# A thirteenth place for one early expert unit, the last sum ahead of a wait, and a last norm in halves

## The chip, the cores and the metric

The kernel runs on one core of one Trainium2 chip. The metric is the device time of one execution in microseconds (us). The engines are TensorE (PE, its weight loads shown as PEld), VectorE (DVE), ScalarE (ACT), GpSimd (POOL) and SyncE (SP), which here only issues DMAs.

## The reference

Two encoder layers over 256 tokens of 1024 values, all in float32:

```python
for layer in range(2):
    hn = rmsnorm(h, mix_norm_pre[layer])
    proj = hn @ w_in[layer]                        # 1024 -> 2048: pooling input, q, k, v
    mix = concat(pool_mixer(...), neighbourhood_attention(...)) @ w_out[layer]
    h = h + rmsnorm(mix, mix_norm_post[layer])
    hn = rmsnorm(h, ffn_norm_pre[layer])
    if layer == 0: f = (silu(hn @ wg) * (hn @ wu)) @ wd        # 1024 -> 4096 -> 1024
    else:          f = moe_swiglu(hn, router, w_gate, w_up, w_down)
    h = h + rmsnorm(f, ffn_norm_post[layer])
```

`moe_swiglu` takes the two best of 8 experts for each token (1024 -> 3584 -> 1024), weights their outputs by a softmax over the two logits, and adds them. With 256 tokens every expert is used, so all 8 experts' weights are read once: 352 MB of the 443 MB that the kernel moves.

## The kernel before

**Stages.** Layer 0's mixing and dense SwiGLU, then layer 1's mixing, stream their weights through a ring of three 2 MB buffers; each float32 weight is split into a high and a low part (`w_hi` by ACT, `ring_lo` by DVE) and multiplied in three passes (L743 to L745). The dense part's hidden values stand in `dhid_hi` and `dhid_lo`. Then comes the routing (L1014: logits, counts, the gather of item 0's tokens), then eight items, one for each expert, then the last norm.

**Items and units.** An item has room for 64 or 96 tokens (`ITEM_CAP`: 64, 96, 96, 64, 96, 64, 96, 64). Its weights come as 24 units of 128 x 3584 float32 (1792 KB, that is 1.835 million bytes, each): 8 units of the gate matrix, 8 of up, 8 of down. PE multiplies a unit as soon as it has landed (`landed`, L1094) and counts it in `unit_done`. The rate at which units arrive and the rate at which PE uses them are what the rest hangs on.

**Places.** Memory has 12 places (`SLOTS`) for units, one behind another from `early` on. Unit n goes to place n % 12, except that the very last goes to place 0 (`SLOT_OF`). So the load of unit n waits until unit n - 12 is done (`TAKEN`, L540 and L546). In the first item the places lie over buffers of layer 1's mixing, and SP waits for each to come free (L518 to L537): the ring buffers, `pt23`, `uT`. Place 11 lies over `h`, `gpost`, `router_sb`. Therefore `h` is first written away to the output tensor ("parked"), one half by POOL (L724, `h_parked`), one by ACT (L1300, `h1_parked`), and unit 11 waits for both (L534 to L538).

**The order of the DMAs.** All unit loads are issued by SP on one queue, in program order; SP stands at each wait, and whatever is behind it in its program waits too. POOL's and ACT's writes go through queues of their own, on the same 16 DMA engines.

**The end.** Unit 191, the last, is loaded in two pieces (L501, L502). Once the last unit of place 11 (number 179) is done, SP loads `h` back and then `gpost`, the last norm's gains (L548 to L550). In the last item PE adds what the items so far have summed (`facc`) to the output banks with identity matmuls (`sum_so_far`, L1080, between units 20 and 21 of the item), runs the rest of the down units, and adds the last item's tokens in `combine_end` (L1071, L1067), token half by token half (t = 0, 1). `last_norm` (ACT L1305, DVE L1573) then squares and sums each half on ACT, multiplies by the gains on DVE, adds to `h` on DVE, and SP writes two pieces of 512 KB (L561).

## Time and profile before

| | |
|---|---|
| median of 3 runs | 1300.39 us (1299.2 to 1303.34) |
| the profiled execution's own time | 1301.04 us |
| its span, first to last instruction | 1299.2 us |
| mean granted TensorE clock | 0.996 |
| PE busy / DVE / ACT / POOL | 97% / 31% / 22% / 8% of the span |
| moved by DMA | 443.44 MB, mean 341 GB/s |
| layer 1's mixing ends, routing begins | at about 473.6 us |
| first matmul of item 0 / last matmul of the last norm's sum | 488.6 us / 1289.6 us |

The page divides the span into 40 slices of 32.5 us. For each it gives the busy tenths of each engine and the mean rate of the DMA engines. A group of instructions of one line is given with its busy time, its mean duration, and the idle time of its engine just before it with what ended it; a wait of PE for a unit shows as "<-DMA unit<-in_moe_...". A timeline row gives start, duration, engine, line, operation, output<-inputs, the count, and in brackets the idle time before it.

### The profile page before, as it was taken

What the parts mean: (1) busy time and instruction counts of PE and PEld (TensorE: products, weight loads), DVE (VectorE), ACT (ScalarE), POOL (GpSimd) and SP (SyncE); (2) the same over time, 40 slices, a digit from 0 to 9 for tenths busy, and PEclk for the clock granted to TensorE, in tenths of its full rate; (3) what the DMA queues carried; (4) which work ended last, traced back from release to release, by engine and by line L of the source; (5) the groups of instructions that cost most, each with busy time, mean ns of one, the idle gap of its engine ahead of it and who ended that gap; (6) DMA issues with size and microseconds to landing.
All of it is one profiled execution on the core that took longest, in us unless ns stands there. A gap on an engine that the chain in (4) does not pass through costs nothing.

```text
span 1299.2 us, 30063 instructions
## 1 busy us (share of the span) xinstructions
PE 1256.6 (97%) x13899; PEld 782.8 (60%) x13899; DVE 402.9 (31%) x559; ACT 284.4 (22%) x430; POOL 108.8 (8%) x238
## 2 busy tenths in 40 slices
PE   9999999999999999999999999999999779999976
PEld 8888999999989883443453354353354244345323
DVE  6876444444576760200310040110030030031011
ACT  5666334444365740001000000001000000100101
POOL 3334300000000305500000000000000000000000
PEclk9999999999999999999999999999999999999999
DMA  9637765565563599999999999999999999999994
GB/s 302 226 113 236 235 237 185 182 238 185 190 235 130 232 376 384 425 426 424 425 425 426 426 424 424 427 425 424 427 423 425 426 425 426 424 426 425 425 425 190
DMA packets 67152, 443.44 MB, mean 341 GB/s; under 512 B 4536, under 2 KB 10816, under 8 KB 42448
## 3 DMA queue, kind: packets, MB, share of 16 engines
q1 hardware_dynamic: 64880, 433.58, 82.4%
q0 software_dynamic: 2000, 7.38, 2.0%
q8 instruction: 111, 1.82, 0.6%
q10 hardware_dynamic: 144, 0.52, 0.1%
q14 instruction: 17, 0.14, 0.0%
HBM read 439.36 MB, written 2.10 MB: 340 GB/s over the span
## 4 chain that ended last, share of the span: by engine, by line
PE 81%; DMA 13%; DVE 2%; SPq 1%; ACT 1%; issue 0%; ACTq 0%; DVEq 0%
PE psum L1101 31%; PE psum L1110 15%; PE psum L743 9%; PE psum L745 9%; PE psum L744 9%; DMA unit<-in_moe_w_up 6%; DMA unit<-in_moe_w_down 4%; DMA gpost<-in_ffn_norm_post 3%; PE psum L1043 1%; PE psum L1056 1%; PE psum L859 1%; DMA ring<-in_w_in 1%; PE psum L850 1%; SPq L391 1%; PE psum L876 1%; PE psum L772 1%
## 5 line engine op out<-in xcount | busy, mean ns | idle before, releaser
L1101 PE MATMUL psum<-unit,xT 128*32 128x448 f32 x5120 | 485.9, 539 | 13.2 <-DMA unit<-in_moe_w_up 13.2
L1101 PEld LDWEIGHTS psum<-unit,xT 128*32 128x32 f32 x5120 | 164.8, 110 | 328.4 <-issue 301.6
L1110 PE MATMUL psum<-unit,hid 128*32 128x256 f32 x4480 | 248.1, 380 | 12.2 <-DMA unit<-in_moe_w_down 10.0
L1110 PEld LDWEIGHTS psum<-unit,hid 128*32 128x32 f32 x4480 | 144.1, 110 | 113.9 <-DMA unit<-in_moe_w_down 14.1
L1793 DVE TENSOR_TENSOR hidp<-hid,psum 128x448 f32<-128x448 f32 x40 | 36.7, 918 | 521.6 <-PE psum L1101 521.6
L743 PE MATMUL psum<-hT_hi,w_hi 128*128 128x256 f32 x656 | 185.1, 282 | 0.0
L745 PE MATMUL psum<-hT_hi,ring_lo 128*128 128x256 f32 x656 | 183.9, 280 | 0.0
L744 PE MATMUL psum<-hT_lo,w_hi 128*128 128x256 f32 x656 | 183.9, 280 | 0.0
L1468 DVE TENSOR_TENSOR ring_lo<-ring,w_hi 128x2048 fp32r<-128x2048 f32 x63 | 146.2, 2328 | 116.1 <-ACT w_hi L1228 115.8
L1228 ACT ACTIVATE w_hi<-ring 128x2048 fp32r<-128x2048 f32 x70 | 133.2, 1909 | 56.2 <-PE psum L745 51.8
L745 PEld LDWEIGHTS psum<-hT_hi,ring_lo 128*128 128x128 f32 x656 | 125.0, 191 | 0.0
L743 PEld LDWEIGHTS psum<-hT_hi,w_hi 128*128 128x128 f32 x656 | 123.2, 188 | 1.9 <-issue 1.4
L744 PEld LDWEIGHTS psum<-hT_lo,w_hi 128*128 128x128 f32 x656 | 123.6, 188 | 0.3
L1404 ACT ACTIVATE spread<-psum 128x512 f32<-128x512 f32 (+1 forms) x8 | 5.6, 704 | 394.6 <-PE psum L1088 394.6
L1418 ACT ACTIVATE hid<-psum 128x448 f32<-128x448 f32 x40 | 21.7, 543 | 209.2 <-PE psum L1101 208.6
L1773 DVE TENSOR_TENSOR facc<-facc,psum 128x512 f32<-128x512 f32 x28 | 17.4, 683 | 119.0 <-PE psum L1056 119.0
L744 PE MATMUL psum<-ring_lo,dhid_hi 128*128 128x512 f32 x128 | 49.8, 389 | 0.0
L743 PE MATMUL psum<-w_hi,dhid_hi 128*128 128x512 f32 x128 | 49.8, 389 | 0.0
L745 PE MATMUL psum<-w_hi,dhid_lo 128*128 128x512 f32 x128 | 49.8, 389 | 0.0
L1426 ACT ACTIVATE y<-psum 128x512 f32<-128x512 f32 x8 | 4.8, 597 | 160.4 <-PE psum L1110 160.4
L745 PEld LDWEIGHTS psum<-w_hi,dhid_lo 128*128 128x128 f32 x128 | 24.0, 188 | 5.0
L744 PEld LDWEIGHTS psum<-ring_lo,dhid_hi 128*128 128x128 f32 x128 | 24.0, 188 | 4.7
(258 smaller groups left out, 954.3 us busy)
## 6 DMA issues: line engine op xcount, KB each, us to landing
unit<-in_moe_w_gate SPq DMA_DIRECT2D x64, 1792.0 KB, 34.5
unit<-in_moe_w_up SPq DMA_DIRECT2D x64, 1792.0 KB, 35.5
unit<-in_moe_w_down SPq DMA_DIRECT2D x63, 1792.0 KB, 34.5
ring<-in_dense_w_gate SPq DMA_DIRECT2D x8, 2048.0 KB, 9.0
ring<-in_dense_w_up SPq DMA_DIRECT2D x8, 2048.0 KB, 9.2
ring<-in_dense_w_down SPq DMA_DIRECT2D x8, 2048.0 KB, 7.8
ring<-in_w_in SPq DMA_DIRECT2D x6, 2048.0 KB, 8.9
ring<-in_w_out SPq DMA_DIRECT2D x4, 2048.0 KB, 8.1
```

Source lines behind the costliest of these rows:

```text
L391: eng.dma_start(dst, src).then_inc(rwords_landed[layer][quarter], 16)
L743: mm(dst, still[0], moving[0], start=start, stop=False)
L744: mm(dst, still[0], moving[1], start=False, stop=False)
L745: return mm(dst, still[1], moving[0], start=False, stop=stop)
L772: ins = mm(dsts[f], w[k][:, dt, f * P:(f + 1) * P], tok[:, dt, :], start=False, stop=kind == 2 and dt == DT - 1, skip_group_check=True)
L1101: ins = mm(bank(half, s)[quad(j)], xT[:, s, dt, :], w[:, at:at + FJ], start=dt == 0, stop=dt == DT - 1)
L1110: ins = mm(down_out[s][quad(j)], e[:, half, s, t, :], w, start=half == t == 0 and s != 2, stop=half == 1 and t == FT - 1, skip_group_check ...
L1228: act.activation(hi, src, ACT.Copy).then_inc(hi_ready, 1)
L1418: act.activation(hid[:, half, s, :], bank(half, s), ACT.Silu).then_inc(silu_done, bank_step(s, groups))
L1468: dve.tensor_tensor(lo, src, hi.bitcast(F32), ALU.subtract).then_inc(split_ready, 1)
L1773: ins = dve.tensor_tensor(part, part, outs[j].rearrange("p (t n) -> p t n", t=NT), ALU.add)
L1793: dve.tensor_tensor(buf.rearrange("p t r -> p r t"), hid[:, half, s, :].rearrange("p (r t) -> p r t", t=FT), bank(half, s).rearrange("p (r ...
```

## The change

Four edits, all in one diff:

1. **A thirteenth place.** `unit_hid` lies over `hT_hi` and part of `hT_lo`, which hold layer 1's transposed tokens until the logits are done, and later `hid` and `hidp`, which are written from the end of item 0's gate part on. Unit 6 (`HID_UNIT`) goes there, once. The units behind it move down one place: unit 7 to place 6, and so on, so that unit 12 is the one in place 11, and unit n > 6 goes to place (n - 1) % 12. SP issues 7 to 11, waits for the logits, issues 6, waits for the parked writes, issues 12.
2. `dhid_hi` and `dhid_lo` begin 64 bytes lower.
3. PE's `sum_so_far` of the last item moves ahead of the wait for the item's unit 20, with the wait for `e_ready` that its banks need.
4. The last norm: `gpost` is loaded back before `h`; ACT squares two banks of a token half while DVE multiplies the other two, and the reverse; the sum with `h` and the output go by half rows (four pieces of 256 KB); DVE waits for `h` only after the gains.

What SP issues around the routing. Names: `unit5` is place 5; before, and then changed:

```order
L504 DMA unit5_124<-in_moe_w_gate 128x3584 [waits pv_done]
L504 DMA unit6_125<-in_moe_w_gate 128x3584 [waits delta_dve_ready,delta_ready]
L504 DMA unit7_126<-in_moe_w_gate 128x3584 [waits half_done]
L504 DMA unit8_127<-in_moe_w_up 128x3584
L504 DMA unit9_128<-in_moe_w_up 128x3584 [waits half_done]
L504 DMA unit10_129<-in_moe_w_up 128x3584
L504 DMA unit11_130<-in_moe_w_up 128x3584 [waits hs_ready,logits_done,h1_parked,h_parked]
L504 DMA unit0_119<-in_moe_w_up 128x3584 [waits unit_done]
```

```order
L507 DMA unit5_124<-in_moe_w_gate 128x3584 [waits pv_done]
L507 DMA unit6_125<-in_moe_w_gate 128x3584 [waits delta_dve_ready,delta_ready]
L507 DMA unit7_126<-in_moe_w_up 128x3584 [waits half_done]
L507 DMA unit8_127<-in_moe_w_up 128x3584
L507 DMA unit9_128<-in_moe_w_up 128x3584 [waits half_done]
L507 DMA unit10_129<-in_moe_w_up 128x3584
L507 DMA unit_hid_131<-in_moe_w_gate 128x3584 [waits logits_done]
L507 DMA unit11_130<-in_moe_w_up 128x3584 [waits hs_ready,h1_parked,h_parked]
L507 DMA unit0_119<-in_moe_w_up 128x3584 [waits unit_done]
```

Between `unit10` and `unit11` stands one load more, which waits for the logits alone; `unit11` keeps the waits for the parked writes, and the load behind it is unit 13, not 12.

What PE has in the last item's down part, around the sum; before, and then changed. `unit8` before and `unit7` after are the place of the item's unit 20:

```order
L1110 MATMUL psum<-unit7_126,hid_112 32x256 x26
L1110 MATMUL psum<-unit8_127,hid_112 32x256 [waits e_ready,unit_landed8]
L1110 MATMUL psum<-unit8_127,hid_112 32x256 x11
L1110 MATMUL psum<-unit8_127,hid_112 32x256 [waits e_ready]
L1110 MATMUL psum<-unit8_127,hid_112 32x256 x11
L1080 MATMUL psum<-facc_111,cst_78 128x256 [waits facc_done,spread_ready]
L1080 MATMUL psum<-facc_111,cst_78 128x256 x5
L1110 MATMUL psum<-unit8_127,hid_112 32x256 [waits unit_landed9]
```

```order
L1116 MATMUL psum<-unit6_125,hid_112 32x256 x26
L1086 MATMUL psum<-facc_111,cst_78 128x256 [waits facc_done,spread_ready,e_ready]
L1086 MATMUL psum<-facc_111,cst_78 128x256 x5
L1116 MATMUL psum<-unit7_126,hid_112 32x256 [waits e_ready,unit_landed7]
L1116 MATMUL psum<-unit7_126,hid_112 32x256 x11
L1116 MATMUL psum<-unit7_126,hid_112 32x256 [waits e_ready]
L1116 MATMUL psum<-unit7_126,hid_112 32x256 x11
L1116 MATMUL psum<-unit7_126,hid_112 32x256 [waits unit_landed8]
```

The six matmuls of the sum stand before unit 20's instead of behind them.

What DVE has in the last norm; before, and then changed:

```order
L1577 ISA [waits h_back,gpost_back]
L1578 TENSOR_TENSOR hs<-psum,gpost 128x1024 [waits comb_done]
L1577 REGISTER_ALU
L1578 TENSOR_TENSOR hs<-psum,gpost 128x1024 [waits comb_done]
L1484 RECIPROCAL st<-st 128x1 [waits rms_post,gained]
L1584 SCALAR_TENSOR_TENSOR h<-hs,st,h 128x1024 [waits dve_step]
```

```order
L1592 ISA [waits gpost_back]
L1593 TENSOR_TENSOR hs_73<-psum,gpost_68 128x512 [waits comb_done]
L1553 TENSOR_SCALAR st_79<-st_79 128x1 [waits squares]
L1596 TENSOR_TENSOR hs_73<-psum,gpost_68 128x512
L1498 RECIPROCAL st_79<-st_79 128x1 [waits rms_post,gained,h_back]
L1547 SCALAR_TENSOR_TENSOR h_67<-hs_73,st_79,h_67 128x512 [waits dve_step]
L1547 SCALAR_TENSOR_TENSOR h_67<-hs_73,st_79,h_67 128x512
```

Each gain multiplication is cut in two with a small one between them, and each addition is cut in two.

The diff:

```diff
--- before.py
+++ after.py
@@ -84,8 +84,9 @@
 PARTS = BANKS - 1
 N_UNITS = NE * UNITS
 LAST_CUT = UNIT - D
-SLOT_OF = [n % SLOTS for n in range(N_UNITS - 1)] + [0]
-assert N_UNITS % SLOTS == 0 and H_SLOT not in SLOT_OF[N_UNITS - SLOTS + H_SLOT:]
+HID_UNIT, HID_SLOT = 6, SLOTS
+SLOT_OF = [HID_SLOT if n == HID_UNIT else (n - (n > HID_UNIT)) % SLOTS for n in range(N_UNITS)]
+assert H_SLOT not in SLOT_OF[N_UNITS - SLOTS + 1:]
 LOADS = [SLOT_OF[:n].count(SLOT_OF[n]) + 1 for n in range(N_UNITS)]
 TAKEN = [max([m for m in range(n) if SLOT_OF[m] == SLOT_OF[n]], default=-1) for n in range(N_UNITS)]
 assert UNITS % EXTRA_SLOTS == 0 and HALF_UNITS * UNIT == FT * D
@@ -190,8 +191,8 @@
         yaT_hi = sb("yaT_hi", [P, 4, S], F32R, over="hT_lo", skip=SHIFT)
         yaT_lo = sb("yaT_lo", [P, 4, S], F32R, over="hT_hi", skip=4 * 4 * S + SHIFT)
 
-        dhid_hi = sb("dhid_hi", [P, 4, S], F32R, over="qT", skip=SHIFT)
-        dhid_lo = sb("dhid_lo", [P, 4, S], F32R, over="kT", skip=SHIFT)
+        dhid_hi = sb("dhid_hi", [P, 4, S], F32R, over="qT")
+        dhid_lo = sb("dhid_lo", [P, 4, S], F32R, over="kT")
         dsilu = sb("dsilu", [P, 2, C4], over="vv")
 
         facc = sb("facc", [P, NT, D], over="prob")
@@ -204,6 +205,8 @@
         pick = sb("pick", [P, NT, CAP], over="poolw", skip=4 * (DT * CAP + TG * DJ + NT * TG * P))
         spread = sb("spread", [P, NT, TG, P], over="gpre")
         units = [sb(f"unit{k}", [P, UNIT], over="early", skip=4 * UNIT * k) for k in range(SLOTS)]
+
+        units.append(sb("unit_hid", [P, UNIT], over="hT_hi"))
 
         ident = cst[:, K_ID:K_ID + P]
         tri = cst[:, K_TRI:K_TRI + P]
@@ -274,7 +277,7 @@
 
         half_landed = [sem(f"half_landed{i}") for i in range(2)]
         w_landed = [sem(f"w_landed{i}") for i in range(RING)]
-        unit_landed = [sem(f"unit_landed{i}") for i in range(SLOTS)]
+        unit_landed = [sem(f"unit_landed{i}") for i in range(SLOTS + 1)]
         unit_done = sem("unit_done")
         hi_ready = sem("hi_ready")
         first_hi = sem("first_hi")
@@ -524,19 +527,20 @@
             load_unit(0, zeroth, 5)
             sp.wait_ge(delta_ready, 3 * DEPTH)
             sp.wait_ge(delta_dve_ready, DEPTH)
-            load_unit(0, zeroth, 6)
+            load_unit(0, zeroth, 7)
             sp.wait_ge(half_done, MH - 2)
-            for u in (7, 8):
+            for u in (8, 9):
                 load_unit(0, zeroth, u)
             sp.wait_ge(half_done, MH)
-            for u in (9, 10):
+            for u in (10, 11):
                 load_unit(0, zeroth, u)
+            sp.wait_ge(logits_done, 1)
+            load_unit(0, zeroth, HID_UNIT)
             sp.wait_ge(h_parked, 16)
             sp.wait_ge(h1_parked, 16)
             sp.wait_ge(hs_ready, 2 * 4)
-            sp.wait_ge(logits_done, 1)
-            load_unit(0, zeroth, 11)
-            for u in range(SLOTS, UNITS):
+            load_unit(0, zeroth, SLOTS)
+            for u in range(SLOTS + 1, UNITS):
                 sp.wait_ge(unit_done, TAKEN[u] + 1)
                 load_unit(0, zeroth, u)
             sp.wait_ge(order_ready, 1)
@@ -546,8 +550,8 @@
                     sp.wait_ge(unit_done, TAKEN[i * UNITS + u] + 1)
                     load_unit(i, expert, u)
             sp.wait_ge(unit_done, max(n for n in range(N_UNITS) if SLOT_OF[n] == H_SLOT) + 1)
+            sp.dma_start(gpost[:, :], ffn_post[1].partition_broadcast(P)).then_inc(gpost_back, 16)
             sp.dma_start(h[:, :, :], out[0].rearrange("(t p) n -> p t n", p=P)).then_inc(h_back, 16)
-            sp.dma_start(gpost[:, :], ffn_post[1].partition_broadcast(P)).then_inc(gpost_back, 16)
             sp.wait_ge(plan_ready, 1)
             extra = sp.value_load(plan[0:1, 7:8], min_val=0, max_val=EXTRA)
             with sp.Fori(0, EXTRA) as n:
@@ -557,9 +561,11 @@
                         sp.wait_ge(unit_done, (n + NE) * UNITS + max(u - EXTRA_SLOTS + 1, 0))
                         load_unit(n + NE, expert, u)
             for t in range(NT):
-                sp.wait_ge(h_ready, 2 * 3 + t + 1)
-                sp.dma_start(out[0, t * P:(t + 1) * P, :], h[:, t, :]).then_inc(out_landed, 16)
-            sp.wait_ge(out_landed, 16 * NT)
+                for j in range(2):
+                    cut = slice(j * C4, (j + 1) * C4)
+                    sp.wait_ge((h_half, h_ready)[j], 2 * 3 + t + 1)
+                    sp.dma_start(out[0, t * P:(t + 1) * P, cut], h[:, t, cut]).then_inc(out_landed, 16)
+            sp.wait_ge(out_landed, 16 * 2 * NT)
 
 
         @block.gpsimd
@@ -1154,6 +1160,10 @@
                     half, u = v // HALF_UNITS, 2 * DT + v
                     h0 = 2 * DT + half * HALF_UNITS
                     row = 7 * (v % HALF_UNITS) // 2
+                    if last and v == HALF_UNITS:
+                        pe.wait_ge(e_ready, ready_count(i, half, groups - 1, groups))
+                        pe.wait_ge(spread_ready, i + 1)
+                        sum_so_far(i)
                     landed(u)
                     for s in range(groups):
                         if v % HALF_UNITS == 0:
@@ -1164,7 +1174,7 @@
                             combine(i - 1, before, comb_out)
                         if not last:
                             turn_picks(i, groups, pa)
-                        if last or extra:
+                        if extra:
                             pe.wait_ge(spread_ready, i + 1)
                             sum_so_far(i)
                     landed(u + 1)
@@ -1304,9 +1314,13 @@
 
             def last_norm(value):
                 for t in range(NT):
+                    squared = by_bank(pt23[:, t, :])
                     act.wait_ge(comb_done, value + t)
-                    act.wait_ge(gained, t + 1)
-                    rms(by_bank(pt23[:, t, :]), total[t], 14 + t).then_inc(rms_post, 1)
+                    square(squared[:, 2:4], total[t][:, 2:4], 30 + t)
+                    act.wait_ge(gained, 2 * t + 1)
+                    square(squared[:, 0:2], total[t][:, 0:2], 14 + t)
+                    act.wait_ge(sum_ready, 4 * 3 + t + 1)
+                    root_of_sums(14 + t).then_inc(rms_post, 1)
 
             def mixing(layer):
                 h0 = 2 * mixing_first_load(layer)
@@ -1572,17 +1586,21 @@
 
             def last_norm(value):
                 dve.wait_ge(gpost_back, 16)
+                for t in range(NT):
+                    gain = [(by_bank(hs[:, t, :])[:, k:k + 2], total[t][:, k:k + 2], by_bank(gpost[:, :])[:, k:k + 2])
+                            for k in (0, 2)]
+                    dve.wait_ge(comb_done, value + t)
+                    dve.tensor_tensor(*gain[0], ALU.mult).then_inc(gained, 1)
+                    dve.wait_ge(squares, 2 + 8 * 3 + 2 * t + 1)
+                    mean_and_eps(14 + t)
+                    dve.tensor_tensor(*gain[1], ALU.mult).then_inc(gained, 1)
                 dve.wait_ge(h_back, 16)
                 for t in range(NT):
-                    dve.wait_ge(comb_done, value + t)
-                    dve.tensor_tensor(by_bank(hs[:, t, :]), total[t], by_bank(gpost[:, :]), ALU.mult).then_inc(
-                        gained, 1)
-                for t in range(NT):
-                    dve.wait_ge(gained, t + 1)
+                    dve.wait_ge(gained, 2 * t + 2)
                     dve.wait_ge(rms_post, 2 * 3 + t + 1)
                     rms_inverse(14 + t)
-                    dve.scalar_tensor_tensor(out=h[:, t, :], in0=hs[:, t, :], scalar=st[:, 14 + t:15 + t],
-                                             in1=h[:, t, :], op0=ALU.mult, op1=ALU.add).then_inc(h_ready, 1)
+                    residual_part(t, 0, 14 + t).then_inc(h_half, 1)
+                    residual_part(t, 1, 14 + t).then_inc(h_ready, 1)
 
             def mixing(layer):
                 h0 = 2 * mixing_first_load(layer)
```

## Rows read from the trace of the kernel before

**Rows 1.** The page's 40 slices: DMA busy tenths, and GB/s.

```profile
DMA  9637765565563599999999999999999999999994
GB/s 302 226 113 236 235 237 185 182 238 185 190 235 130 232 376 384 425 426 424 425 425 426 426 424 424 427 425 424 427 423 425 426 425 426 424 426 425 425 425 190
```

**Rows 2.** Stretches: length, busy us of five engines, clock, DMA share, GB/s.

```profile
485.00:490.00 5.00, 5.00 (x51) 2.04 (x53) 2.52 (x12) 1.50 (x2) 0.00 (x0) 0.74 0.33 89
490.00:495.00 5.00, 5.00 (x54) 2.47 (x50) 0.66 (x5) 0.00 (x0) 0.89 (x4) 1.00 0.95 376
495.00:500.00 5.00, 5.00 (x58) 1.69 (x52) 0.00 (x0) 0.00 (x0) 3.92 (x15) 1.00 1.00 406
```

**Rows 3.** The page's costliest groups: PE on gate and up units, on down units.

```profile
L1101 PE MATMUL psum<-unit,xT 128*32 128x448 f32 x5120 | 485.9, 539 | 13.2 <-DMA unit<-in_moe_w_up 13.2
L1110 PE MATMUL psum<-unit,hid 128*32 128x256 f32 x4480 | 248.1, 380 | 12.2 <-DMA unit<-in_moe_w_down 10.0
```

**Rows 4.** Timeline, 473 to 493 us: issues by SP and ACT, logits on PE.

```profile
473.64 1.01 SPq L504 DMA_DIRECT2D unit<-in_moe_w_up  x2
477.69 0.39 ACTq L1300 DMA_DIRECT2D out<-h  x1
480.56 1.95 PE L791 MATMUL psum<-router_sb,hT_full 128*128 128x8 f32 x16 [0.23 <-ACT hT_full L1264]
...
488.45 0.33 SPq L504 DMA_DIRECT2D unit<-in_moe_w_up  x1
...
491.83 0.33 SPq L504 DMA_DIRECT2D unit<-in_moe_w_up  x1
```

**Rows 5.** Issue to landing: the two parked writes; the unit issued at 488.45.

```profile
DMA to landing us min/median/max: 4.5/7.6/10.7
...
DMA to landing us min/median/max: 8.5/8.5/8.5
```

**Rows 6.** Issue to landing of the units issued from 780 to 800 us.

```profile
DMA to landing us min/median/max: 17.9/18.8/20.9
```

**Rows 7.** Timeline of PE's last 30 us.

```profile
1266.04 3.66 PE L1110 MATMUL psum<-unit,hid 128*32 128x256 f32 x64 [1.48 <-DMA unit<-in_moe_w_down]
1270.34 2.80 PE L1110 MATMUL psum<-unit,hid 128*32 128x256 f32 x48 [0.64 <-DMA unit<-in_moe_w_down]
1273.07 2.86 PE L1080 MATMUL psum<-facc,cst 128*128 128x256 f32 x12
1275.85 9.75 PE L1110 MATMUL psum<-unit,hid 128*32 128x256 f32 x176
...
1281.94 3.18 PEld L1110 LDWEIGHTS psum<-unit,hid 128*32 128x32 f32 x64 [0.32 <-DMA unit<-in_moe_w_down]
...
1288.45 1.15 PE L1071 MATMUL psum<-y,spread 32*128 32x256 f32 x16
```

**Rows 8.** Timeline of DVE in the last norm.

```profile
1288.60 2.36 DVE L1578 TENSOR_TENSOR hs<-psum,gpost 128x1024 f32<-128x1024 f32 x2 [32.31 <-DMA gpost<-in_ffn_norm_post]
...
1293.06 1.28 DVE L1584 SCALAR_TENSOR_TENSOR h<-hs,st,h 128x1024 f32<-128x1024 f32 x1
```

**Rows 9.** The earlier norms' half-row operations: lines by form, and a timeline piece.

```profile
L1553 DVE TENSOR_TENSOR hs<-psum,gpost 128x512 f32<-128x512 f32 x4 | 2.7, 685 | 0.5 <-ACT junk L1269 0.5
L1269 ACT ACTIVATE junk<-psum 128x512 f32<-128x512 f32 x4 | 2.4, 594 | 6.5 <-PE psum L745 6.5
L1539 DVE TENSOR_SCALAR st<-st 128x1 f32<-128x1 f32 x4 | 0.6, 152 | 5.0 <-ACT junk L1269 4.8
...
475.41 1.42 DVE L1533 SCALAR_TENSOR_TENSOR h<-hs,st,h 128x512 f32<-128x512 f32 x2
```

**Rows 10.** The two output writes: issue to landing, and the stretch that holds their bytes.

```profile
DMA to landing us min/median/max: 3.9/4.2/4.4
...
1293.00:1296.60 3.60, 0.00 (x0) 0.00 (x0) 1.31 (x2) 0.00 (x0) 0.00 (x0) 0.52 0.73 283
```

**Rows 11.** A stretch of a dense down part; columns as in Rows 2.

```profile
374.00:378.00 4.00, 4.00 (x19) 3.34 (x18) 2.87 (x7) 2.40 (x8) 0.00 (x0) 1.00 0.23 83
```

## The prediction

> **What bounds the kernel now.** I read the DMA line of the 40 slices first [rows 1]. From the 17th slice on (520 us) the DMA engines are full: 422 to 427 GB/s in slice after slice until the last. Before that they are not: 130, 232, 376 and 384 GB/s in the four slices from 390 us. So from the routing on, the kernel is a stream of 192 units, and its end is set by when the stream began to flow and how many bytes it still had to bring, unless PE is slower. Next PE's waits [rows 3]: in the items it waits 13.2 + 12.2 = 25.4 us, nearly all for units. The waits reach right up to the end: PE gets units 4.3 us apart there (waits end at 1266.04 and 1270.34 [rows 7]). The very last weight load that waited for a landing is at 1281.94, with the 64 matmuls of the last unit behind it [rows 7]. So the stream, not PE, sets the end, and PE would have to lose over 25 us of slack before it did.
>
> Then the place where the stream is not full though it could be [rows 2]. From 485 to 490 us it moves 89 GB/s, from 490 to 495 376, from 495 to 500 406. Against 425 that lacks 5 x (336 + 49 + 19) = 2.02 MB, or 4.75 us of stream. Why it runs dry is in the issues [rows 4]: SP issues units 9 and 10 at 473.64 and 474.0, and the next one only at 488.45. What it stood at is the second parked write: issued by ACT at 477.69, 10.7 us to landing [rows 4, 5], which is 488.4. The logits were done at 480.56 + 1.95 = 482.5 [rows 4], six us earlier.
>
> **The change, term by term.**
>
> *The thirteenth place.* A unit that needs only the logits is issued at about 482.5 and takes the time in which the engines would be idle. It is 1.835 MB, at 425 GB/s 4.32 us; the hole is 4.75 us. The unit issued at 488.45 landed 8.5 us later, at 497.0 [rows 5]; in the new order that issue is unit 12's, and the engines still work on unit 6 until about 490, so the later issue's own start-up is covered too. Unit 13 is issued when unit 0 is done, at 491.83 as unit 12 was before [rows 4], while the stream has unit 12 to bring until 494. So each unit from 13 on lands when its forerunner did: **one unit earlier, 4.3 us**. From above the term is bounded by the whole hole, 4.75; from below by 0, if the new load only pushes the parked write (first rival). I take 4.3: the filling is a whole unit and the hole holds it.
>
> Is it still there at the end? The stream must not run dry later. Units issued between 780 and 800 us land after 17.9 at least [rows 6], the shortest since the start; a load on an empty queue took 8.5 [rows 5]. So 9.4 us of work was ahead of each; 4.3 less leaves 5.1. And PE, which waits 25.4 us, follows: it waits about as long and does so 4.3 us earlier.
>
> *The sum ahead of a wait.* Before, it stands at 1273.07 for 2.86 us [rows 7], directly behind unit 20; PE is then late for unit 21 and catches up until 1281.94, where it waits 0.3 us for the last unit's first piece. In the new order everything landed 4.3 us earlier: unit 19's 64 matmuls end at 1265.4, the sum at 1268.3 (unit 20 landed at 1266.0), then at 9.75 / 176 = 0.055 us each the 48 + 64 + 48 matmuls of units 20 to 22 to 1277.2 or so, and the last unit's first piece lands at 1277.65. Same wait, same end: 1285.6 - 4.3 = 1281.3. The move by itself gives **0**, because the landing of the last unit covers it; if that cover were gone it would be worth the 0.64 us of idle in front of unit 20 [rows 7]. Bounds 0 and 0.64.
>
> *gpost before h.* DVE began at 1288.60 after waiting for gpost [rows 8]. The first token half's sum was complete about 2.1 us before the second (20 matmuls lie between, of which the last 16 take 1.15), whose last matmul ends at 1288.45 + 1.15 = 1289.60 [rows 7], so gpost cost DVE 1.1 us at its start. But what counts is the time from 1289.60, call it T1, to DVE's end at 1293.06 + 1.28 = 1294.34 [rows 8]: 4.74 us.
>
> *The last norm in halves*, by the half-row operations of the earlier norms [rows 9]. ACT and DVE each start 0.1 us behind T1. DVE: gain 0.68, ACT's square 0.59 and its 0.15 to store the sum are over about then; 0.15 for the mean; gain 0.68: T1 + 1.7. The first half of tokens did the same from T1 - 2.1 and is over. Then reciprocal 0.2 and two additions 1.42 for the first tokens: T1 + 3.3; the same again: **T1 + 5.0**. That is 0.3 later than before: two half operations cost more than one, and nothing of DVE's queue is left out. Behind it the output: the write that ends last took 4.4 us to landing, and the 1.05 MB of both writes fill 3.6 us at 283 GB/s [rows 10], so 512 KB are some 1.4 us of transfer. A quarter of the output as the last piece is 256 KB: 0.7 less at the same rate, 0 if its rows of half the length run at half the rate. I take 0.6, nearer the row. Sum of the tail: 0.3 lost, 0.6 won, **0.3 gained**. Bounds: a gain of 1.1 if halves overlap better than the sum of their parts; a loss of 0.7 if DVE's second gain must wait for ACT (one square of 0.59 more) and the small write wins nothing.
>
> *h back behind gpost.* h was the earlier of the two before and gpost landed at 1288.5; both together now land by 1288.5 - 4.3 = 1284.2, and DVE wants h at T1 + 1.7 = 1287.0. Cost 0.
>
> *The 64 bytes.* PE does not wait in the dense part. In 4.00 us of it 18 weight loads are busy 3.34 us [rows 11], so each could grow by 0.037 us unseen; ACT's and DVE's passes over these buffers have idle time around them. Cost 0; bounds in the last rival.
>
> **Sum**: 4.3 + 0 + 0.3 = 4.6 us. Against the profiled execution's own 1301.04 that is 1296.4; this execution is 0.65 above the median of the runs shown (1300.39), so the forecast is **1295.8**, a gain of 0.35%. Its own range is 1294.5 to 1297.0.
>
> **Rival 1, the parked write is pushed.** The chance that edit 1 does not do what it says. Unit 12 still waits for ACT's write to be landed, and now a unit stands on the same 16 engines beside it. For it: the write took 10.7 us where POOL's, issued with little ahead of it, took 4.5 [rows 5], and it landed only after the stream had run dry. If unit 6's 4.3 us go ahead of the write's last bytes, it lands at 492.7, the load behind it starts to flow a us later, and the hole is only moved: the term is 0.4 instead of 4.3. Against it: after 485 the stream moved only 5 x 89 = 445 KB [rows 2], one us at the full rate, so unit 10 and the write's bytes ended together at about 486. That is what turns taken piece by piece would give, and then the write is through before unit 6 has its turn. Time 1300.39 - 0.4 - 0.3 = 1299.7; in between when it is pushed by part. Chance 0.15.
>
> The Trainium skill bears on it (DMA: Bandwidth & Descriptors, section Queues, rings and completion order): an engine changes between queues only at packet boundaries, each packet some 9 to 17 descriptors, and a completion is written only after every earlier write of that engine, across its queues. By that rule a whole packet of unit 6 could stand before the write's end, and rival 1 would hold. No row of this trace shows packets. The landing at 488.4, right after the stream ran dry, does not contradict it.
>
> **Rival 2, the stream runs dry later.** Between 780 and 800 us, if a load needed 18 - 4.3 = 13.6 us of lead rather than 8.5, the stream would lose there what it won: 1300.39 - 0.3 = 1300.1. Against: 5.1 us of slack worked out above. Chance 0.03.
>
> **Rival 3, slower.** The lower buffers make PE's weight loads of `dhid_hi` and `dhid_lo` slower: 128 x 3 = 384 of them, one for each pass. It decides from 0.037 us more for each [rows 11]; beyond that every 0.01 us is 3.8 us. To end 3.9 us slower it must also eat the 4.6: 8.5 / 384 = 0.022 more, from 3.34 / 18 = 0.186 to 0.245 us a load, time 1304.3. Nothing in the trace speaks for it. Chance 0.04.
>
> **How the numbers follow.** The forecast has 0.78. About 0.3% (3.9 us) is what a measurement of this kernel tells from no change, and 4.6 is little above it: with an uncertainty of a us in the sum and as much in the medians (the three runs before span 4.1 us), I give the forecast's case three chances in four to come out beyond 3.9. Faster 0.78 x 0.76 + a little of rival 1 = 0.61; slower 0.04 + 0.01; the rest, 0.34, within 0.3%. The range takes in rival 1's middle and most of its far end: 1293.8 to 1299.4.
>
> **What would show it.** In the changed profile: SP issues a gate unit at about 482.5 and an up unit at 488.4 to 488.9, ACT's parked write still needs about 10.7 us, and the stretch 485 to 490 moves over 350 GB/s (right), or the hole stands at 490 to 495 instead (rival 1). PE's waits stay near 25 us in sum; the wait for the last unit's first piece ends near 1277.6; DVE's first gain starts with the sum of the first tokens, not with gpost; DVE ends 5.0 us behind the last matmul. PE's weight loads in the dense part stay at 0.186. I am wrong if the last unit lands less than 3 us earlier, or if the norm's halves take over 5.7 us from the last matmul.

## The result, and the profile after

| | before | changed |
|---|---|---|
| median | 1300.39 us (5 runs, 1298.55 to 1303.34) | 1291.92 us (5 runs, 1290.7 to 1292.2) |
| ratio | | 0.9929, 95% interval 0.9918 to 0.9941 |
| profiled execution: own time, span | 1301.04, 1299.2 us | 1291.72, 1289.9 us |
| logits end | 482.5 us | 477.6 us |
| last matmul ends | 1289.60 us | 1281.08 us |

The kernel is 8.5 us faster; 4.6 was forecast, and 1291.92 lies below the range. Between the two profiled executions the span (first to last instruction) falls by 9.3 us.

**The stream.** The page's DMA tenths and GB/s of the changed kernel:

```profile
DMA  9637765565563699999999999999999999999994
GB/s 304 228 109 237 231 243 192 190 247 188 189 225 131 251 401 427 425 426 425 425 424 425 425 426 417 427 424 425 426 424 424 426 426 426 425 425 423 426 424 188
```

The 15th and 16th slices rise from 376 and 384 [rows 1] to 401 and 427. Four stretches of it, columns as in [rows 2]:

```profile
480.00:485.00 5.00, 4.34 (x58) 1.91 (x60) 2.54 (x13) 1.50 (x2) 0.00 (x0) 1.00 1.02 435
485.00:490.00 5.00, 5.00 (x54) 2.36 (x50) 0.66 (x5) 0.00 (x0) 1.39 (x6) 1.00 1.02 433
490.00:495.00 5.00, 5.00 (x60) 1.75 (x56) 0.00 (x0) 0.00 (x0) 4.04 (x15) 1.00 0.98 417
495.00:500.00 5.00, 5.00 (x56) 1.69 (x52) 0.00 (x0) 0.00 (x0) 3.74 (x16) 1.00 1.03 433
```

The hole of 89 GB/s is gone. Routing begins almost 5 us earlier here (see below), so the stretch to lay beside the hole is 480 to 485 us, with 435 GB/s. In a run that is as early but has no thirteenth place (a1 in the experiments) the same stretch shows the hole:

```profile
480.00:485.00 5.00, 4.34 (x64) 1.78 (x52) 1.88 (x10) 1.50 (x2) 0.00 (x0) 1.00 0.66 216
```

The issues around it, from the timeline (logits on PE, SP's loads, ACT's parked write), and the parked write's issue to landing:

```profile
472.82 0.39 ACTq L1310 DMA_DIRECT2D out<-h  x1
475.69 1.95 PE L797 MATMUL psum<-router_sb,hT_full 128*128 128x8 f32 x16 [0.24 <-ACT hT_full L1274]
477.68 0.33 SPq L507 DMA_DIRECT2D unit_hid<-in_moe_w_gate  x1
482.41 11.47 SPq L507 DMA_DIRECT2D unit<-in_moe_w_up  x4
```

```profile
out<-h ACTq DMA_DIRECT2D x1, 512.0 KB, 9.5
```

Unit 6 is issued behind the logits, unit 12 when the parked write is landed, 4.73 us later. The write took 9.5 us, not more than the 10.7 of [rows 5].

But everything here is also 4.87 us earlier than in [rows 4]: the logits start at 475.69 instead of 480.56. That part was not forecast, and most of it comes from the dense part. It takes PE 263.73 us from its first gate matmul to the end of its last down part, 267.94 before: 4.21 us less. (PE comes to it 0.45 us earlier, and 0.2 are won behind it.) There PE never waits, in either kernel. PE on the split weights, one line of the page each, of before and of the changed kernel:

```profile
L743 PE MATMUL psum<-hT_hi,w_hi 128*128 128x256 f32 x656 | 185.1, 282 | 0.0
```

```profile
L749 PE MATMUL psum<-hT_hi,w_hi 128*128 128x256 f32 x656 | 183.1, 279 | 0.1
```

Three nanoseconds on the mean of one. A matmul is in the records longer than the distance to the next, so the pace is better read from a stretch that begins with the first matmul of a piece and ends with the first of the next. The dense part runs in turns: a gate/up piece (192 matmuls of 256 columns; the first one has 288, the last 96) and a down part behind it (48 of 512). Here are one of each, before:

```profile
155.16:177.77 22.61, 22.61 (x193) 22.61 (x192) 11.94 (x8) 9.19 (x7) 0.00 (x0) 1.00 0.53 187
177.77:188.65 10.88, 10.88 (x50) 9.02 (x49) 4.58 (x2) 4.32 (x3) 0.00 (x0) 1.00 0.89 335
```

The same two in the changed kernel:

```profile
155.12:176.90 21.78, 21.78 (x194) 21.78 (x192) 11.89 (x8) 9.21 (x7) 0.00 (x0) 1.00 0.55 194
176.90:187.89 10.99, 10.99 (x51) 9.03 (x50) 4.58 (x2) 4.32 (x3) 0.00 (x0) 1.00 0.90 345
```

At the same clock of 1.00, 22.61 / 192 = 117.8 ns a matmul before and 21.78 / 192 = 113.4 after; the down part 10.88 / 48 = 226.7 and 10.99 / 48 = 229.0. Over the dense part that is 6 x 192 + 96 = 1248 matmuls x 4.35 ns = 5.4 us won, and 1.1 lost in eight down parts (0.3 in the first, which runs at 233.4 ns, and 0.11 in each of the others). The first gate/up piece, from 110 us on, is not faster: 33.9 us for 288 before, 34.0 after. Together that is the 4.2 us.

**The end.** The items' groups of the page, then PE's last 30 us, to be laid beside [rows 3] and [rows 7]:

```profile
L1107 PE MATMUL psum<-unit,xT 128*32 128x448 f32 x5088 | 482.6, 539 | 11.4 <-DMA unit<-in_moe_w_up 10.6
L1116 PE MATMUL psum<-unit,hid 128*32 128x256 f32 x4480 | 248.4, 380 | 11.8 <-DMA unit<-in_moe_w_down 9.6
```

```profile
1256.15 3.66 PE L1116 MATMUL psum<-unit,hid 128*32 128x256 f32 x64 [1.50 <-DMA unit<-in_moe_w_down]
1259.74 2.86 PE L1086 MATMUL psum<-facc,cst 128*128 128x256 f32 x12
...
1270.34 2.80 PE L1116 MATMUL psum<-unit,hid 128*32 128x256 f32 x48 [0.61 <-DMA unit<-in_moe_w_down]
1273.41 3.66 PE L1116 MATMUL psum<-unit,hid 128*32 128x256 f32 x64 [0.27 <-DMA unit<-in_moe_w_down]
...
1279.93 1.15 PE L1077 MATMUL psum<-y,spread 32*128 32x256 f32 x16
```

PE's waits in the items are 11.4 + 11.8 = 23.2 us in sum, 25.4 before. PE still waits for the last unit (0.27 us, as 0.32 before), which lands 1281.94 - 1273.41 = 8.53 us earlier. From there to the last matmul's end it is 7.67 us (7.66 before). Then DVE and ACT:

```profile
1279.00 0.69 DVE L1593 TENSOR_TENSOR hs<-psum,gpost 128x512 f32<-128x512 f32 x1 [32.61 <-PE psum L1077]
1280.19 0.60 ACT L1279 ACTIVATE pt<-psum 128x512 f32<-128x512 f32 x1 [2.46 <-issue]
1284.84 1.41 DVE L1547 SCALAR_TENSOR_TENSOR h<-hs,st,h 128x512 f32<-128x512 f32 x2
```

DVE ends at 1286.25, 5.18 us behind the last matmul (4.74 before). The output ends 3.65 us behind that (4.88 before). So 9.3 = 8.53 - 0.44 + 1.23.

### The profile page after: what moved, and what is told of

It is laid out like the page before. It is cut to its first block, busy times and chain, and to the rows that moved or that the text cites. A ratio compares the mean times of both kernels' runs of the same rounds, so it can differ in the third digit from the quotient of the medians.

```text
span 1289.9 us, 30073 instructions
## 1 busy us (share of the span) xinstructions
PE 1249.9 (97%) x13899; PEld 776.4 (60%) x13899; DVE 405.3 (31%) x565; ACT 284.8 (22%) x434; POOL 108.2 (8%) x238
## 4 chain that ended last, share of the span: by engine, by line
PE 83%; DMA 11%; DVE 2%; SPq 1%; ACT 1%; issue 1%; ACTq 0%; DVEq 0%
PE psum L1107 32%; PE psum L1116 16%; PE psum L749 9%; PE psum L751 9%; PE psum L750 9%; DMA unit<-in_moe_w_down 7%; DMA unit<-in_moe_w_up 3%; PE psum L1049 1%; PE psum L865 1%; PE psum L1062 1%; DMA ring<-in_w_in 1%; PE psum L856 1%; ACT pt L1279 1%; SPq L394 1%; PE psum L882 1%
## 5 line engine op out<-in xcount | busy, mean ns | idle before, releaser
L1107 PE MATMUL psum<-unit,xT 128*32 128x448 f32 x5088 | 482.6, 539 | 11.4 <-DMA unit<-in_moe_w_up 10.6
L1116 PE MATMUL psum<-unit,hid 128*32 128x256 f32 x4480 | 248.4, 380 | 11.8 <-DMA unit<-in_moe_w_down 9.6
L1116 PEld LDWEIGHTS psum<-unit,hid 128*32 128x32 f32 x4480 | 144.0, 110 | 114.0 <-DMA unit<-in_moe_w_down 14.4
L1791 DVE TENSOR_TENSOR facc<-facc,psum 128x512 f32<-128x512 f32 x28 | 17.4, 683 | 117.7 <-PE psum L1062 117.7
L749 PEld LDWEIGHTS psum<-w_hi,dhid_hi 128*128 128x128 f32 x128 | 24.1, 188 | 5.0
```

The lines of the kernel that those rows point to most:

```text
L749: mm(dst, still[0], moving[0], start=start, stop=False)
L1107: ins = mm(bank(half, s)[quad(j)], xT[:, s, dt, :], w[:, at:at + FJ], start=dt == 0, stop=dt == DT - 1)
L1116: ins = mm(down_out[s][quad(j)], e[:, half, s, t, :], w, start=half == t == 0 and s != 2, stop=half == 1 and t == FT - 1, skip_group_check ...
L1791: ins = dve.tensor_tensor(part, part, outs[j].rearrange("p (t n) -> p t n", t=NT), ALU.add)
```

## The experiments

Each median has its ratio to runs of the kernel before on the same chip beside it (those lay at 1300.3 to 1301.4 us); "pace" is ns a matmul in the one profiled execution, of the first gate/up piece / the first down part / the later gate/up pieces. The later down parts run at 226.7 to 227.0 with the old addresses; with the lower ones at 228.9 where the gate/up pieces run at 113.4 or 113.5, and at 229.4 where they run at 117.8 (e3: 228.9 behind a piece at 114.0, 229.4 behind one at 118.3).

| run | median us | ratio, 95% | pace in its profile |
|---|---|---|---|
| a1 lower buffers only | 1296.67 | 0.9974, 0.9961 to 0.9987 | 114.0 / 228.9 / 113.5 |
| a2 all but the lower buffers | 1297.02 | 0.9975, 0.9965 to 0.9986 | 117.6 / 227.1 / 117.8 |
| a3 place only | 1296.4 | 0.9975, 0.9966 to 0.9983 | 114.0 / 227.0 / 117.8 |
| a4 sum and norm only | 1301.08 | 1.0015, 1.0006 to 1.0024 | 114.0 / 227.0 / 117.8 |
| the changed kernel again | 1293.37 | 0.9944, 0.993 to 0.9957 | 118.0 / 233.4 / 113.4 |
| a6 lower buffers and place | 1293.4 | 0.9941, 0.9927 to 0.9954 | 118.0 / 229.4 / 117.8 |
| c2 changed, norm and output as before | 1293.06 | 0.9944, 0.993 to 0.9957 | 114.0 / 228.9 / 113.5 |
| d1 changed, halves only at the end | 1291.51 | 0.9926, 0.9913 to 0.994 | 114.0 / 228.9 / 113.5 |
| a5 place, unit 6 issued late | 1299.44 | 0.9986, 0.9977 to 0.9996 | 117.7 / 227.6 / 117.8 |
| e3 d1 and PE stands | 1297.58 | 0.9978, 0.9968 to 0.9987 | 118.0 / 233.4 / 114.0 and 118.3 in turn |
| f1 d1, old buffers, short matmul | 1292.4 | 0.9926, 0.9913 to 0.994 | 117.6 / 227.1 / 113.5 |

**One part at a time.** a1 is the second edit of the diff on the kernel before, a3 the first, a4 the third and fourth, a2 all but the second.

> The kernel before with the dense buffers 64 bytes lower and nothing else. Theory S (the addresses set PE's pace): the matmuls of the dense gate and up parts come every 113.5 ns from the second down part on, as in the changed kernel, not every 117.8; routing begins 4.5 to 5 us earlier and the time is 1295.5 (1295 to 1296.5). Rival T (one of the other edits, or chance, set the pace): 1300.4, spacing 117.8.

> The changed kernel with the dense buffers back at their old addresses. Theory S: 117.8 ns again, routing at the old time, and the gain left is the forecast's: hole filled 4.3 to 4.8, tail 0.3 to 0.8: 1295.5 (1294.8 to 1296.3). Rival T: 1292, spacing 113.5.

> The kernel before with the thirteenth place alone (old addresses, old sum, old norm). The forecast's first term: 4.3 us, 1296.1; the hole at 485 to 490 us is full. Rival 1 of the prediction (the parked write is pushed): 1299.7 and a hole behind 490. A third reading, that at the end an engine behind the others eats a part: 1297.

> The kernel before with the moved sum and the last norm in halves (gpost before h), old places and addresses. The forecast's tail: 0.3 gained, 1300.1. From the changed kernel's trace, where the output landed over a us sooner: 0.8 gained, 1299.6. If gpost's late landing was what held the old norm: 1.1 gained or more.

By the medians the 64 bytes alone are worth 3.7 us, the place alone 4.0, and the sum and the norm alone lose 0.7. By the ratios it is 3.4, 3.3 and a loss of 2.0. Theory S holds: the pace of 113.5 comes with the 64 bytes (a1) and goes with them (a2, which misses its 1295.5 by 1.5 us). a4 came out the wrong way for all three of its readings. The stretch of a3 that had been the hole is full, while the pace stays at 117.8:

```profile
485.00:490.00 5.00, 5.00 (x60) 1.97 (x60) 1.71 (x8) 1.50 (x2) 0.00 (x0) 0.80 1.02 436
```

**Does filling the hole pay, or the longer lead?** In a5, against a3:

```diff
-            sp.wait_ge(logits_done, 1)
-            load_unit(0, zeroth, HID_UNIT)
             sp.wait_ge(h_parked, 16)
             sp.wait_ge(h1_parked, 16)
             sp.wait_ge(hs_ready, 2 * 4)
+            sp.wait_ge(logits_done, 1)
+            load_unit(0, zeroth, HID_UNIT)
```

> The thirteenth place alone (buffers, sum and norm as before), but unit 6 is issued only behind the waits for both parked writes, together with unit 12, at 488 to 489 us. Theory (the place is worth what it fills of the hole at 485 to 490 us): the hole stays, 485 to 490 moves about 90 GB/s as before, and the time is that of before within 0.6 us, 1300.4. Rival (one place more gives the stream more lead everywhere, wherever it is issued): 1296.4 as with the place alone.

```profile
488.80 0.33 SPq L507 DMA_DIRECT2D unit_hid<-in_moe_w_gate  x1
489.17 6.01 SPq L507 DMA_DIRECT2D unit<-in_moe_w_up  x2
```

```profile
485.00:490.00 5.00, 5.00 (x27) 3.28 (x30) 2.89 (x16) 1.50 (x2) 0.00 (x0) 0.50 0.58 206
490.00:495.00 5.00, 5.00 (x55) 1.84 (x47) 0.90 (x2) 0.00 (x0) 0.00 (x0) 0.86 0.89 360
```

The hole stays (206 and 360 GB/s), and 0.8 of a3's 4.0 us are left by the medians, 1.8 of its 3.3 by the ratios. So filling the hole pays, and the larger lead without it pays something too: the expected 0.6 us was missed. How much is not pinned. The executions hint at when. Those of a low mean granted clock (0.994 and 0.995) take 1299.3 to 1300.7 us in a5 and 1301.3 to 1303.5 before, on the same chip; at 0.997 to 0.999 it is 1297.8 to 1300.3 and 1298.7 to 1300.0. That would be a lead that cushions a stretch in which PE is slow, and gives little where there is none; this was not tested.

**Combinations.** a6 is the first and second edit together; c2 takes the fourth edit back except the order of the loads; d1 keeps ACT's squares and DVE's gains whole and halves only the additions and the output:

> The changed kernel once more, so that the next three stand beside it on the same chip. 1291.9 if the first measurement was typical; the single edits measured so far (3.7 + 4.0 - 0.7 us by their medians) add up to 7.0, which would be 1293.4.

> The changed kernel without its third and fourth edit: old norm, old sum, h before gpost. If the tail's edits are neutral, the same time as the changed kernel within 0.5 us; by the forecast 0.3 slower; by the run with the tail alone (0.15% slower than before) it is up to 1 us faster than the changed kernel.

> The changed kernel with the old last norm and whole output rows, but gpost still before h and the sum still ahead of the wait. With gpost on time the old norm should end 4.4 us behind the last matmul (it does so in the run with the thirteenth place alone) against 5.2 in halves, and its output takes 4.1 to 4.5 instead of 3.65 to 3.9: total 0.3 us faster than the changed kernel if these add, equal if not.

> A candidate: gains and squares over whole rows as in the old norm, additions and output in halves as in the new. DVE ends 4.6 us behind the last matmul (4.4, and 0.14 for cutting the additions), the output lands 3.75 later: 0.5 to 0.7 us faster than the changed kernel. If the halves of the squares did help, it is slower than it by as much.

The changed kernel again stands at 1293.37, so two measurements of it differ by 1.4 us, and a6, c2 and d1 cannot be told from it by their times. What the norm costs is read from the profiles, from the last matmul's end to the span's end: the old norm took 8.50 to 9.29 in eleven profiles with it and 9.62 in the one of before, where `gpost` came late; the new one 8.69 to 9.10 in four; d1's 8.31 to 8.47 in four (d1, and e3, f1, f2 built on it). DVE ends 5.18 us behind the last matmul with the squares in halves and 4.54 in d1, so they cost 0.6; from DVE's end the output takes 3.50 to 3.94 in quarters and 4.09 to 4.88 in two pieces.

The profiled execution of a6 took 1298.28 us where its other four took 1291.0 to 1294.28. In it the pace is the old one, with the low buffers:

```profile
155.50:178.12 22.62, 22.62 (x194) 22.61 (x192) 11.93 (x8) 9.19 (x7) 0.00 (x0) 1.00 0.53 187
178.12:189.12 11.00, 11.00 (x50) 9.02 (x49) 4.59 (x2) 4.32 (x3) 0.00 (x0) 1.00 0.90 346
```

So the address does not by itself make PE faster. The next runs ask what keeps and what changes the pace.

**Which down part decides.** Before, with the lower address chosen by the dense block:

```diff
-        dhid_hi = sb("dhid_hi", [P, 4, S], F32R, over="qT", skip=SHIFT)
-        dhid_lo = sb("dhid_lo", [P, 4, S], F32R, over="kT", skip=SHIFT)
+        dhid_at = [[sb(..., over="qT", skip=n), sb(..., over="kT", skip=n)] for n in (0, SHIFT)]
+        def dhid_of(b): return dhid_at[0 if b == 0 else 1]     # b1; b2: b > 0; b5: b >= 4
```

b3 lowers `dhid_hi` alone.

> The kernel before; lower addresses in down part 0 alone. Theory L: 113.5 in the two parts behind it, 117.8 from down part 1 on; 0.7 us gained by the routing. Theory E: 113.5 throughout, about 5 us.

> The kernel before; old addresses in down part 0 alone, 64 bytes lower in all others. Theory L: 117.8 for the two parts behind down part 0, 113.5 afterwards, 4.2 us gained by the routing. Theory E: 117.8 throughout, nothing gained. A mixed reading, after the one profile with low buffers that stayed at 117.8: once slow, low buffers alone don't lift it out; then as theory E here and in the first of these runs.

> The kernel before; dense hidden buffers at the old addresses for down parts 0 to 3, 64 bytes lower for 4 to 7. Theory L (each gate and up part's pace is set by where the down part before it had its weights): 117.8 ns a matmul up to the fourth down part, 113.5 behind the fifth; down parts 226.7 and then 228.9 ns; routing 2.1 to 2.6 us earlier than before. Theory E (the pace is set once, on entry, and kept): one pace in all parts from the second on.

> The kernel before with only dhid_hi 64 bytes lower, which PE loads as weights in two of three passes; dhid_lo, loaded in every third pass, stays. If the last weights of a down part (dhid_lo's) set the pace, 117.8 as before; if the majority does, 113.5; down parts between 226.7 and 228.9 ns.

One execution each, in the order of the four texts: 1302.27, 1298.91, 1299.46 and 1297.23 us (before 1301.71). The times of single executions decide nothing here; the paces do. b2 tells most. Its first gate/up piece ran at 114.0; here are the one old-address down part behind it, the next gate/up piece, and the first down part with low addresses:

```profile
143.05:153.94 10.89, 10.89 (x50) 9.01 (x49) 4.58 (x2) 4.32 (x3) 1.30 (x1) 1.00 0.55 193
153.94:176.55 22.61, 22.61 (x193) 22.61 (x192) 11.93 (x8) 9.19 (x7) 0.00 (x0) 1.00 0.51 187
176.55:187.56 11.01, 11.01 (x50) 9.02 (x49) 4.59 (x2) 4.32 (x3) 0.00 (x0) 1.00 0.89 344
```

114.0 goes in, 22.61 / 192 = 117.8 comes out, and the low-address down parts behind it (229.4) leave it so to the end. b5 shows the same with its first low down part at 277 us. b1 entered its low down part at 118.0 and left it at 117.8. b3 ran at 113.4 from its second piece on: `dhid_hi` alone is enough. So theory L is out (b2, b5), and theory E too, because the old addresses turn 114.0 into 117.8 (b2). The mixed reading, that once slow, lower buffers don't lift it out, fits these four runs, but not the changed kernel, which came out of a first piece at 118.0 with 113.4. In all profiles with neither a short matmul nor a stand: a down part at the old addresses leaves 117.8, whatever went in (46 of 46). One at the low addresses keeps 114 (4 of 4: a1, c2, d1, b3) and keeps 117.8; out of a first piece at 118.0 it came with 113.4 twice (the changed kernel, both times) and with 117.8 twice (a6, b1). These four differ in the down part itself: 233.4 ns a matmul in the changed kernel, 229.4 in a6 and b1. That holds throughout for lower buffers: 228.9 or 233.4 in a down part goes with 113.5 behind it (35 of 35), 229.4 with 117.8 (17 of 17). Whether the first piece runs at 114.0 or at 117.6 to 118.0 changes from one profile to the next; what chooses it is not known.

**A phase, or a state that a stand resets.** A stand is here a wait of PE until its own pipeline is empty. With the old addresses, a short matmul (e1) or a stand behind the down part (e2), ahead of each up block but the first:

```diff
+                            if what == "up" and b and c == 0:
+                                mm(bank[:, 0:64], parts[0][:, 0, 0:P], hT_hi[:, 0, 0:64], start=True, stop=True)
```

```diff
+                        if what == "up" and b and c == 0:
+                            pe.wait_ge(half_done, h0 + 2 * j)
```

> Before, with the silu buffers at their old addresses, and one matmul of 64 columns more ahead of each up block but the first, right behind the down part (7 in all; its result is overwritten). Theory 1 (PE's pace of 113.5 or 117.8 ns for a matmul of 256 columns is a phase between its weight loads and matmuls that a down part leaves and the next block inherits, so that another matmul between them can shift it): some or all blocks run at 113.5 to 114, logits up to 5 us earlier, 477 instead of 482. Rival (the pace is kept until PE stands still, or is set by something outside PE): 117.8 in all blocks, logits at 482 to 483 (seven short matmuls cost 0.3).

> Before, with the silu buffers at their old addresses, and ahead of each up block but the first PE waits until its own down part has ended (7 waits, its pipeline is empty then). Theory 1 (standing still for a moment sets the pace anew, as the norms and the mixing between the layers do): blocks behind a wait run at 113.5 to 114 at least part of the time, logits 2 to 4 us earlier than 482 (each wait costs 0.1 to 0.3). Rival (a pipeline that runs empty for 0.2 us changes nothing): 117.8 in all blocks, logits at 482.5 to 484.

e1, the first later gate/up piece (193 matmuls with the short one) and the down part behind it; then e2's piece:

```profile
155.37:177.27 21.90, 21.90 (x195) 21.90 (x193) 11.88 (x8) 9.21 (x7) 0.00 (x0) 1.00 0.54 193
177.27:188.16 10.89, 10.89 (x50) 9.01 (x49) 4.58 (x2) 4.32 (x3) 0.00 (x0) 1.00 0.91 344
```

```profile
155.55:177.43 21.88, 21.88 (x192) 21.88 (x193) 11.88 (x8) 9.21 (x7) 0.00 (x0) 1.00 0.55 193
```

21.90 / 193 = 113.5, and e2's 21.88 / 192 = 114.0, in all seven pieces of both (114.6 in e2's last one of 96); times 1295.4 and 1298.91, one execution each. e2's logits start 3.1 us earlier than before, e1's 4.4. One more matmul of 64 columns at the old addresses does what the 64 bytes did, and leaves the down parts at 227.0. The rivals of both runs are out. With the low addresses:

> The candidate (thirteenth place, lower buffers, sum moved, whole-row gain with halves only for the last additions and the output, gpost first) with the same 7 waits of PE for its own down part. Theory 1 (a stand sets the pace anew to the fast one): every execution keeps 113.5, the executions spread less, median 1291 to 1292.5. Rival (the stand can also bring the slow pace, or leaves it): 1292 to 1295, with the pages at 117.8 in some blocks.

> The candidate with the LOW silu buffers and the seven short matmuls. Theory (phase; the low buffers keep what they find, the short matmul changes it): the pace is not 113.5 throughout but turns over from block to block or goes to 117.8 (as e3's 114.0 and 118.3 in turn), 1293 to 1297. Rival (a short matmul always brings the fast pace): 113.5 throughout, 1291.

e3, two gate/up pieces with a stand ahead of each, 33 us apart; then f2's gate/up piece and down part:

```profile
155.94:177.82 21.88, 21.88 (x192) 21.88 (x193) 11.88 (x8) 9.21 (x7) 0.00 (x0) 1.00 0.55 193
189.04:211.75 22.71, 22.71 (x192) 22.71 (x193) 11.93 (x8) 9.19 (x7) 0.00 (x0) 1.00 0.54 190
```

```profile
155.29:178.01 22.72, 22.72 (x194) 22.72 (x193) 11.93 (x8) 9.19 (x7) 0.00 (x0) 1.00 0.52 186
178.01:189.21 11.20, 11.20 (x50) 9.08 (x49) 4.59 (x2) 4.32 (x3) 0.00 (x0) 1.00 0.89 338
```

The same stand gives 114.0 and 118.3 in turn, with down parts at 228.9 and 229.4 between them; the same short matmul gives 117.7 and 233.4 throughout (one execution, 1298.95 us). Neither sets the fast pace by itself; what comes behind it depends on what the down part left. That this is a phase between weight loads and matmuls fits all of it, but no row shows one. e3's theory, that a stand brings the fast pace, is refuted.

**A version meant to pin the pace.** f1 is d1 with the old addresses and the short matmul:

> The candidate with the silu buffers at their OLD addresses and the seven short matmuls of e1. Theory (a down part with the old addresses always leaves the same phase, and the short matmul turns it into the fast one): 113.5 in every execution, so the executions spread less than with the low buffers; against before 4.4 from the pace (as e1's logits), 4.0 from the place, 0 to 0.5 from the tail: 1291.5 to 1292.5. Rival (e1's pace was chance of one execution): executions spread to 1297, median 1294 to 1297.

```profile
155.49:177.39 21.90, 21.90 (x194) 21.89 (x193) 11.88 (x8) 9.21 (x7) 0.00 (x0) 1.00 0.55 193
```

1292.4 us (1289.94 to 1293.16 in five executions), ratio 0.9926. It beats the kernel before, and is not to be told from the changed one (0.9929). Its profile entered at 117.6 and ran at 113.5 all the same. That the pace is pinned in every execution is not shown: one was profiled, and the five spread over 3.2 us, against 4.0 in d1 and 1.5 and 2.0 in the changed kernel.

**What else moves an execution: the granted clock.** Within some 4 us from the start of the logits' row, some profiled executions have PE's clock fall to 0.50 (1.2 GHz) for 3.4 or 6.8 us; others stay at 1.00 (2.4 GHz). PE's program there is the same in all of them: the logits' 16 matmuls of 8 columns, four of 256 columns, six of one column. Why the clock falls in some is open. d1's profile, and that of the changed kernel measured again, in the same stretch:

```profile
478.00:483.00 5.00, 5.00 (x31) 3.22 (x34) 2.69 (x15) 1.50 (x2) 0.00 (x0) 0.50 1.01 426
```

```profile
478.00:483.00 5.00, 4.82 (x48) 3.02 (x48) 3.78 (x21) 1.23 (x2) 0.00 (x0) 1.00 1.02 409
```

From the start of the logits' row to PE's last matmul:

| low clock behind the logits | without the thirteenth place | with it, issued early |
|---|---|---|
| none | 808.6 to 809.3 us (a1, a4, b2, b5) | 804.8 to 805.6 us (the changed kernel twice, c2, f1) |
| 3.4 us | 809.0, 810.5 (before, b1) | 805.7 to 806.0 (a2, a3, a6) |
| 6.8 us | 811.0, 811.6 (e2, b3) | 808.5, 808.6 (e3, d1) |

(e1 and f2 had 3.4 us of it much later, at 1044 and 1048 us, and took 808.0 and 805.3.) Two things follow. The place gives a gain in every line, by the middles 3.7, 3.9 and 2.8 us, whatever the pace ahead of it. (a5, with 6.8 us of low clock, took 807.9: in this one execution the late place was worth as much.) And 6.8 us at the low clock cost some 3 us. The changed kernel's profile had none of it, the one of before 3.4 us. The times show it too: of the 35 executions of the kernel before beside a1 to a4, the ten with a mean granted clock of 0.998 or more took 1298.5 to 1299.8 us, the twelve with 0.993 to 0.995 1300.9 to 1303.2.

## Why the prediction was wrong

**The 64 bytes: the step that failed.** "PE does not wait in the dense part ... each could grow by 0.037 us unseen ... Cost 0", and rival 3 let them make PE only slower. They are worth 4.2 us of PE's time in the dense part of the profile, and 3.7 alone on the median (3.4 by the ratio). The row weighed [rows 11] was a down part, the place with 16% of slack on PEld, and absence of waits was taken for absence of effect. But an engine that never waits is the bound of its stretch, and the change in its pace went through to the end: a1's logits start 5.6 us earlier than before, and its last matmul ends 5.3 earlier. In the gate/up pieces PEld is busy 22.61 of 22.61 us, with no slack at all; these rows were in the trace of before. They gave no price, since all later pieces in it run at 117.8, but they gave no reason for 0 either. The term should have had a range on both sides. Why the address decides the pace stays open.

The Trainium skill would have sent me there (Perfetto Trace Analysis, section Identifying the Most-Contended Engine): TensorE's headroom is judged by its useful operations against the peak and by the weight loads' busy share, not by the matmuls' busy share. The trace agrees: matmuls are busy 100% of both kinds of piece, weight loads 100% of the gate/up pieces and 83% of the down parts. The Trainium skill also says (TensorE: Matmul & The Clock Gate, section Back-to-back issue gap) that in a stream of weight loads and matmuls the spacing is set by both. No run here separates the two. By its formula for an isolated matmul, N/2.4 + 2.5, one of 256 columns would take an estimated 109 ns, where the runs show 113.4 to 118.3, and its sustained 131 ns for 512 columns is not what they show (226.7 to 233.4). The measurement decides: here one shape has several spacings, some kept for hundreds of matmuls.

**The thirteenth place: right.** 4.3 forecast, 4.0 measured alone (3.3 by the ratio); the hole was filled (4.73 us between the two issues). Rival 1 is out: the parked write needed 9.5 to 10.6 us beside unit 6's load (ten profiles), 8.7 to 10.7 without it (ten). So the rule on packets cited there had no effect that can be seen here. Rival 2 came true in small part. Units issued between 780 and 800 us now land after 13.7 at least (17.9 before), as the 13.6 worked out there, and the stream does fall short there; before and changed:

```profile
790.00:795.00 5.00, 5.00 (x88) 2.64 (x84) 0.00 (x0) 0.87 (x2) 0.00 (x0) 1.00 1.01 427
```

```profile
790.00:795.00 5.00, 5.00 (x60) 1.80 (x56) 0.00 (x0) 0.00 (x0) 0.00 (x0) 1.00 0.99 393
```

The 25th slice has 417 GB/s instead of 424 (a3: 415). Over 32.5 us that is some 0.5 us of stream. The slack of 5.1 us, reckoned from a load on an empty queue (8.5), was too large.

**Not all of it arrived in the profile.** 4.87 + 4.73 = 9.6 us earlier at unit 12, 8.53 at the last landing. About half a microsecond of the difference went at 790 us (above). The last stretch up to that landing, of before and of the changed kernel:

```profile
1270.00:1282.00 12.00, 11.66 (x176) 7.26 (x180) 0.00 (x0) 0.00 (x0) 0.00 (x0) 1.00 0.58 240
```

```profile
1260.00:1273.00 13.00, 11.65 (x172) 6.84 (x171) 0.00 (x0) 0.00 (x0) 0.00 (x0) 1.00 0.60 249
```

For its last 12 us the stream ran on little more than half of its engines' time, in both. That the engines are full "in slice after slice until the last" was read from an average over 32.5 us. All loads had long been issued by then, so some of the 16 engines seem to end later than others; the trace does not tell them apart, and it was not tested.

**The sum moved: right at 0.** The last unit's landing still ends PE's wait, with the same 7.67 us behind it.

**The tail: wrong sign, small.** 5.0 forecast for DVE, 5.18 measured; but the 4.74 it was held against had the late `gpost` in it, and eleven other profiles show 4.41 to 4.53 with the old norm. ACT began its first square at 1280.19, 1.2 us behind DVE's first gain, and not 0.1 behind the sums as assumed. The 2.46 us in front of it are put down to "issue"; in the program ACT's loop for further items stands there, but no run shows that it is the cause. The output won some 0.6 as forecast against an old norm's common 4.1 to 4.5 us, so in the profiles the two nearly cancel. Alone, the third and fourth edits lose 0.7 us by the median and 2.0 by the ratio (0.8 to 3.1); no profile shows a loss of that size, and where it arises stays open.

**Sum.** 4.3 + 0 + 0.3 was forecast; 4.0 - 0.7 and 3.7 for the 64 bytes are 7.0, against 8.5 and 7.3 in two measurements. By the ratios the single edits add up to 4.7 only, against 9.2 and 7.3. So the sum does not close. Part of it can be the granted clock, which moves an execution by some 3 us; the first five of the changed kernel had 0.996 to 0.998, and those of before beside a1 to a4 0.991 to 0.999. The pace can differ between executions of one kernel too: of a6's five the profiled one, at 117.8, took 1298.28 and another with the same granted clock 1291.0, but only one execution of each kernel has a trace.

## What to carry to other kernels

A stretch in which an engine never waits is its bound: price every edit that touches its operands there with a range on both sides, and read its pace as time over count from the first instruction of a piece to the first of the next, not as the mean duration of one. When an edit that should do nothing moves the time, look at the pace of the busiest stretch in several executions before explaining it, and at the granted clock of each. A place for one load more is worth at least the hole that it fills, so look at what the issue waits for and count what stands idle until then. Compare a hole with the same event in the other profile, not with the same microsecond.
